# Modulation rows: weight units summed in pairs by ScalarE and GpSimd before TensorE reduces them

### What does this kernel compute?

```python
silu_c = jax.nn.silu(c)                                   # 1 x 1024
for i in range(DEPTH):                                    # 2 layers
    sh1, sc1, g1, sh2, sc2, g2 = jnp.split((silu_c @ ada_w[i] + ada_b[i])[:, None, :], 6, axis=-1)
    hl = rms_norm(x, norm_mix_pre[i]) * (1 + sc1) + sh1
    ...                                                   # mixer: mamba_mixer or conformer_mixer
    x = x + g1 * rms_norm(yl, norm_mix_post[i])
    hl = rms_norm(x, norm_ffn_pre[i]) * (1 + sc2) + sh2
    ...                                                   # mixture of experts
    x = x + g2 * rms_norm(fl, norm_ffn_post[i])
```

### What does the change do?

For the 36 units done in the loop, ScalarE multiplies the even unit of each pair in place by its column of silu(c) (one activation over 128 x 2048). GpSimd multiplies the odd unit by its own column and adds it to the even one, in four pieces of 512 columns, each addition after a wait for its own scaling. TensorE then does four matmuls for the pair, with a block of ones as the stationary operand. The first four units, ahead of the loop, are done as before. The middle pair's matmuls (`units(at + 2)`) move behind `outputs(g)`. ScalarE's scalings stand after `take_z(0)` (for the loop's first pair), after the SiLU of parts 0 and 1 of the next group, and between `take(g + 1, 2)` and `take(g + 1, 3)`.

```diff
@@ tensor
+            all_ones = c.cst[:, C_ONE:C_ONE + 32].unsqueeze(1)
...
             def units(n0):
 
+                if n0 >= FIRST_UNITS:
+                    r, k = n0 // KD, n0 % KD
+                    if k == 0:
+                        pe.wait_ge(ada_sb, r)
+                    pe.wait_ge(pair_summed, 4 * ((n0 - FIRST_UNITS) // 2 + 1))
+                    four(all_ones, ring[n0 % RING], 0, k == 0, k == KD - 2).then_inc(unit_done, 2)
+                    return
                 for n in (n0, n0 + 1):
                     r, k = n // KD, n % KD
                     if k == 0:
-                        pe.wait_ge(ada_sb, r) if r else pe.wait_ge(row_sb, 1)
+                        pe.wait_ge(row_sb, 1)
                     pe.wait_ge(rest_landed[n % RING], 16 * (n // RING) + 16)
                     four(b.ones, ring[n % RING], k, k == 0, k == KD - 1).then_inc(unit_done, 1)
...
+                outputs(g)
                 if busy:
                     units(at + 2)
-                outputs(g)
...
+        @block.gpsimd
+        def _(pool):
+            for n in range(FIRST_UNITS, UNITS, 2):
+                pool.wait_ge(rest_landed[(n + 1) % RING], 16 * ((n + 1) // RING) + 16)
+                pool.wait_ge(pair_scaled, (n - FIRST_UNITS) // 2 + 1)
+                for q in range(4):
+                    cols = slice(512 * q, 512 * q + 512)
+                    pool.tensor_scalar(ring[(n + 1) % RING][:, cols], ring[(n + 1) % RING][:, cols], b.scv[:, (n + 1) % KD, 0:1], None, ALU.mult).then_inc(unit_scaled, 1)
+                    pool.wait_ge(unit_scaled, 4 * ((n - FIRST_UNITS) // 2) + q + 1)
+                    add = pool.tensor_tensor(ring[n % RING][:, cols], ring[n % RING][:, cols], ring[(n + 1) % RING][:, cols], ALU.add)
+                    add.then_inc(pair_summed, 1)
...
@@ scalar
+            def scale_unit(n):
+
+                act.wait_ge(rest_landed[n % RING], 16 * (n // RING) + 16)
+                signal(act, act.activation(ring[n % RING], ring[n % RING], ACT.Copy, scale=b.scv[:, n % KD, 0:1]), pair_scaled, (n - FIRST_UNITS) // 2 + 1)
...
             take_z(0)
+            scale_unit(FIRST_UNITS)
 
             for g in range(G):
                 more = g + 1 < G
+                at = FIRST_UNITS + 6 * g
...
                 if more:
                     take(g + 1, 0)
                     silu(g + 1, 0)
+                    if at < UNITS:
+                        scale_unit(at + 2)
                     take(g + 1, 1)
                     silu(g + 1, 1)
+                    if at < UNITS:
+                        scale_unit(at + 4)
...
                 if more:
                     take(g + 1, 2)
+                    if at + 6 < UNITS:
+                        scale_unit(at + 6)
                     take(g + 1, 3)
                     silu(g + 1, 2)
```

More of the change, by code:

```diff
@@ L252, in ssd @@
     ssd_dve, ssd_act = c.sem("ssd_dve"), c.sem("ssd_act")
+    pair_scaled, unit_scaled, pair_summed = c.sem("pair_scaled"), c.sem("unit_scaled"), c.sem("pair_summed")
     ident = c.cst[:, C_ID:C_ID + P]
```

### What did one profiled run look like?

One profiled execution on the slowest core, in us unless ns is written; L12 is line 12 of the kernel. 1 busy time (PEld: TensorE's weight loads), 2 busy tenths in 40 slices (PEclk: granted clock), 3 DMA queues, 4 the chain that ended last, 5 costly groups with the idle time before them and its releaser, 6 DMA issues. The chain is left out here.

```text
span 1653.9 us, 19861 instructions
## 1 busy us (share of the span) xinstructions
PE 1504.6 (91%) x7570; PEld 787.0 (48%) x7570; DVE 663.3 (40%) x1322; ACT 413.3 (25%) x720; POOL 3.7 (0%) x6
## 2 busy tenths in 40 slices
PE   4999999999969799999989949996979999998994
PEld 2655565566444344444534418644434444453441
DVE  2677787778152122222222226735213222222222
ACT  4333333333031122222212211033112222222221
POOL 0000000000000000000000000000000000000000
PEclk9999999999989899999999979998989999999997
DMA  9766566645256799999999937408979999999993
GB/s 380 270 250 254 213 242 257 267 165 217 89 235 289 290 422 428 422 427 424 428 424 425 426 131 319 117 3 333 385 298 418 426 424 426 424 428 424 425 426 162
DMA packets 58201, 529.89 MB, mean 320 GB/s; under 512 B 6821, under 2 KB 10341, under 8 KB 15482
## 3 DMA queue, kind: packets, MB, share of 16 engines
q1 hardware_dynamic: 58106, 528.61, 78.1%
HBM read 526.45 MB, written 2.14 MB: 320 GB/s over the span
## 5 line engine op out<-in xcount | busy, mean ns | idle before, releaser
L1136 PE MATMUL pt<-gu,bc 128*32 128x512 f32 (+2 forms) x1408 | 295.4, 610 | 24.1 <-DMA gu<-in_gate_up 21.9
L388 PE MATMUL pa<-hT,gu 128*128 128x512 f32 (+1 forms) x512 | 198.3, 543 | 1.9 <-ACT hT L601 1.9
L1370 DVE TENSOR_REDUCE wsl<-pt 64x1 f32<-64x3 f32 (+2 forms) x128 | 20.2, 158 | 431.7 <-PE pt L1151 429.2
L1136 PEld LDWEIGHTS pt<-gu,bc 128*32 128x32 f32 (+2 forms) x1408 | 88.3, 127 | 184.1 <-issue 153.2
L1173 PE MATMUL pt<-dn,actT 128*64 128x512 f32 (+2 forms) x592 | 160.0, 597 | 0.0
L1388 DVE TENSOR_TENSOR ys<-pt,ys 128x512 fp32r<-128x512 f32 x108 | 74.7, 692 | 177.4 <-ACT ys L1230 177.4
L1136 PE MATMUL pt<-guy,bc 128*64 128x512 f32 (+2 forms) x320 | 141.3, 594 | 3.4 <-DMA guy<-in_gate_up 3.4
L1136 PE MATMUL pt<-gux,bc 128*64 128x512 f32 (+1 forms) x320 | 142.0, 595 | 0.0
L388 PEld LDWEIGHTS pa<-hT,gu 128*128 128x128 f32 x512 | 97.1, 191 | 91.2 <-issue 87.1
L1113 PE MATMUL pa<-ys,st 128*128 128x512 f32 x432 | 130.2, 424 | 2.9 <-DVE ys L1388 2.9
L1221 ACT ACTIVATE sg<-pt 128x256 f32<-128x256 f32 x54 | 20.8, 385 | 388.5 <-PE pt L1136 388.5
(11 more groups left out here) (342 smaller groups left out, 1715.5 us busy)
## 6 DMA issues: line engine op xcount, KB each, us to landing
gu<-in_gate_up SPq DMA_DIRECT2D x88, 2048.0 KB, 23.8
dn<-in_down SPq DMA_DIRECT2D x74, 1024.0 KB, 23.4
guy<-in_gate_up SPq DMA_DIRECT2D x20, 2048.0 KB, 22.5
gux<-in_gate_up SPq DMA_DIRECT2D x20, 2048.0 KB, 26.0
hT<-in_down SPq DMA_DIRECT2D x36, 1024.0 KB, 27.2
dn<-in_ada_rest SPq DMA_DIRECT2D x28, 1024.0 KB, 16.7
gu<-in_w_in SPq DMA_DIRECT2D x7, 3072.0 KB, 10.9
dny<-in_down SPq DMA_DIRECT2D x18, 1024.0 KB, 25.6
```

What stands on the lines that cost most here:

```text
L388: mm = pe.matmul(out[:, 0:2 * T - t0], w[:, k, :], c.hT[:, k, t0:2 * T], start=k == 0, stop=k == KD - 1)
L1136: mm = pe.matmul(pt[rows[i], 0, :], XT[:, k, rows[i]], m.gu[at % GU_SLOTS][:, 512 * k:512 * (k + 1)], start=k == 0, stop=k == KD - 1)
L1370: dve.tensor_reduce(m.wsl[rows, :], pieces[rows, i, :], AX.X, ALU.add).then_inc(wsl_ready, 1)
```

### How fast was the old version?

| | before |
|---|---|
| median of three runs (lowest to highest) | 1658.71 us (1656.41 to 1660.8) |
| the profiled execution's own time | 1656.04 us |
| its span in the trace | 1653.9 us |
| TensorE busy (PE) | 1504.6 us, 91% |
| VectorE busy (DVE) | 663.3 us, 40% |
| ScalarE busy (ACT) | 413.3 us, 25% |
| GpSimd busy (POOL) | 3.7 us, 0%, 6 instructions |
| mean rate of the DMA queues | 320 GB/s |
| landing of one 1 MB unit, median | 16.7 us |

### What happened to the run time?

| | before | after |
|---|---|---|
| median of four runs on one chip | 1658.86 us | 1733.57 us (1731.98 to 1736.15) |
| the profiled execution's span | 1653.9 us | 1729.9 us |
| iterations 0 to 5, first transposes to first transposes | 275.6 us | 354.5 us |
| TensorE busy in them | 274.3 us | 281.6 us |
| TensorE waiting in them, for GpSimd and for VectorE | 0 and 1.3 us | 57.2 and 15.8 us |

The account below looks back on a forecast made before the run. TensorE was taken as the limit before, the middle pair's chain after: 38.0 us + P, with P = 10, gives a 48 us period, 2.2 us more in six iterations, 13 us in all: about 1672 us, between 1650 and 1700.

Parts of the forecast that it names:

- TensorE is the limit of the iteration: In iteration 2 of the group loop TensorE works 45.8 us from transposes to transposes with no idle gap.
- the halved matmuls spare it 17 us: TensorE's weight-unit pairs: 0.96 us saved a pair, 2.9 us an iteration, 17 us over 18 pairs; unhindered period 42.9 us.
- The middle pair hangs on a chain: Next group's first SiLU ends 17.35 us after the transposes, then ScalarE's scaling 1.91, GpSimd's work, TensorE's last stretch 18.7 us.
- 38.0 us + P: Iteration period along the middle pair's chain, P being GpSimd's time; the period is the larger of this and 42.9 us.
- break-even: GpSimd's time on the middle pair at which the change neither gains nor loses: forecast at P = 7.8.
- P is about 10 us: GpSimd's four scalings (0.9 us each) and four additions (1.35 us each), 9 us, plus about 1 us for handovers and first wait.
- VectorE may slow GpSimd and be slowed: VectorE is busy through most of the iteration; if this raised GpSimd's time to P = 14, the kernel would take 1696 us.
- Only the period of the pairs changes: Six iterations lengthen by 2.2 us each, 13 us in all; TensorE's last stretch is 19.6 less 0.96, 18.7 us.

### Why was the prediction wrong?

The forecast was 1672 us, in a range of 1650 to 1700; the kernel took 1733.57 us. The direction was right, the size was not: 13 us were forecast and 75 measured.

**Main cause.** GpSimd works 11.6 to 15.7 us on a pair, and 12.9 to 13.5 us on each middle one. TensorE stands in its own order of work until that pair is summed; meanwhile GpSimd and VectorE slow each other, so that VectorE's results come late as well; and behind the waits TensorE runs at a lower clock. With the halved matmuls alone, no scaling and no addition, the kernel took 1641.7 us, and the full change 1733.6, so the helpers cost 92 us. The six iterations in which they work show where: with the same matmuls, TensorE waited 57.2 us for GpSimd instead of 0 and 15.8 us for VectorE instead of 3.4, and was busy 281.6 us instead of 258.8, at a granted clock of 0.88 instead of 1.00.

The wait and the slowing are each large. With every wait kept but GpSimd's work turned into memsets of its undisturbed length, which read nothing, the kernel took 1712.0 us, 70 more than with the halved matmuls alone. With TensorE and its weights left as before and the helpers' scalings and additions run beside it on zeros, it took 1709.8 us, 53.0 more than before. The two overlap: together they cost 92 us, less than the sum of 70 and 53. Neither run isolates its part. With memsets beside an unchanged TensorE that waits for none of them, the kernel still took 20.5 us more than before, and ScalarE's scalings are in all three.

Point by point:

- *TensorE is the limit of the iteration, and the halved matmuls spare it 17 us.* Right. With no helpers at all, and each pair's four matmuls done on one unit, the kernel took 1641.7 us, 15.4 us less than before, or 0.86 us a pair where 0.96 was forecast.
- *The middle pair hangs on a chain: the SiLU of the next group, ScalarE's scaling, GpSimd, then TensorE's last stretch; the period of an iteration is 38.0 us + P, GpSimd's time on a pair.* The mechanism was right. In iteration 2 of the six, TensorE waited 11.34 us for GpSimd's last addition. The sum had an omission: the middle pair's own matmuls, 0.96 us, come after GpSimd, so it should have said 38.9 + P, with break-even at 6.9 us.
- *P is about 10 us.* Mis-sized. It took the price of a scaling from a memset, counted once for each operand, 0.9 us. GpSimd's scaling of 512 columns took 1.56 us at its fastest and up to 2.0 us in this pair, beside VectorE; the estimate of an addition, 1.35 us, stood well against 1.26 us. So P is 11.7 us undisturbed (4 x 1.56 and 4 x 1.26, with 0.4 us of gaps), and 13.4 us as it ran. Yet with 38.9 + 13.4 the forecast's sum gives only 1698 us, 39 more than before and still inside its range.
- *VectorE may slow GpSimd and be slowed; at P = 14 the same sum gives 1696 us.* This is the step that failed and took the time out of the range: it put the collisions into P alone, and held the rest of the period fixed at 38 us. Of the 79 us by which the six iterations grew, 39 are in that sum and about 40 are not. VectorE's busy time in the six iterations rose from 209.4 to 260.4 us. Its four decay operations around the start of iteration 2 took 7.6 us instead of 4.9, and the SiLU that the chain hangs on ended 20.05 us after the iteration's first transposes, not 17.35.
- *Only the period of the pairs changes.* TensorE's stretch behind the wait grew from 19.6 to 21.95 us. In the 13.2 us that hold the wait its granted clock was 0.65, and in the 14.0 us behind it 0.84, between its levels of 1.2 and 2.4 GHz (0.5 and 1); it was 1.00 there before. The pair after the wait took 1.94 us, against 1.06 elsewhere, and the projections 11.81, against 10.48.

For iteration 2 these terms close: 20.05 + 2.20 + 13.43 + 21.95 = 57.6 us, where 17.35 + 1.91 + 10 + 18.7 = 48.0 was forecast. Of the 9.6 us between them, 3.4 are P, 2.7 the stretch ahead of the chain, 0.3 ScalarE and its handover, 1.0 the omission and 2.2 the slower clock. Iterations 0 and 4 were longer still, 64.6 and 63.6 us. There the middle pair ends a round of modulation rows, VectorE finishes that round late, and TensorE waits 5.85 and 5.42 us for it ahead of the next transposes, against 0.57 and 0.56 us before. In iteration 0 TensorE also waited 8.01 us for the first pair, on which GpSimd spent 15.7 us. The forecast had no such terms.

That the wait for GpSimd alone does not explain the time is shown by two runs. With the middle pair moved behind 10.5 us of projections, the waits for GpSimd fell from 57.2 to 19.5 us but only 13.7 us came back (1719.8 us), as the waits for VectorE rose from 15.8 to 35.8 us. With GpSimd's scalings put ahead of its wait for ScalarE, the same work with about half of the exposed chain, 34.0 us came back (1699.6 us), where 48 were expected from the chain alone.

The collisions follow the kinds of instruction. VectorE's SCALAR_TENSOR_TENSOR over 512 columns, with two inputs in SBUF, took 752 ns before, 988 ns beside GpSimd's scalings and additions, and 752 ns beside memsets. Its TENSOR_SCALAR over 256 columns took 353 ns before, 629 ns beside the scalings and additions, and 1154 ns beside memsets. The Trainium skill, "SBUF — State Buffer", section "Who interferes with whom", says that a VectorE instruction with two SBUF inputs contends with a GpSimd instruction that reads SBUF but not with one that only writes, and that `tensor_scalar` can take the shared pair of ports in its two-port mode. The 988 and 752 ns agree with the first, and the 1154 ns with the second, though no run shows in which mode it ran.

The Trainium skill, "GPSIMD Engine Reference", section 4.1, calls GpSimd roughly line-rate for operations with one input. These runs differ: the scaling, with one tensor input, took 1.56 us, longer than the addition of two at 1.26 us, and the measurement decides.

### What carries over to other kernels?

Price an engine's operation by that operation, not by another one that it ran, and when its result is awaited in another engine's order of work, count all pieces behind the last input. Before giving GpSimd elementwise work, ask what VectorE does in the same microseconds: here VectorE was busy for 35.5 of each 45.8 us, and work beside it that TensorE never waited for (ScalarE's scalings included) cost 53 us. Count also what the waits cost in clock: of the 92 us, 23 were the same matmuls busy longer. A gross gain of 0.86 us a pair on the limiting engine cannot pay for 13 us of work a pair on an engine that disturbs the next one in line.

### What did the runs show of the hardware?

- GpSimd over 128 x 512 float32: TENSOR_SCALAR with a column of scalars 1.56 us, TENSOR_TENSOR 1.26 us; a memset 1.60 us over 1800 columns. On zeros, beside a VectorE that was busy for 274.0 of 322.6 us, the means of the first two were 1.96 and 1.39 us.
- A GpSimd memset, which reads nothing, stretched VectorE's 128 x 256 TENSOR_SCALAR from 353 to 1154 ns and left its instructions with two inputs in SBUF alone (752 and 1225 ns, as before).
- Beside GpSimd's scalings and additions, VectorE's TENSOR_TENSOR over 128 x 512 with one input in PSUM kept its 0.69 us; with both in SBUF its means by line were 0.72 to 1.03 us, against 0.69 before.
- After a wait of 11.3 us TensorE ran below its full clock for the next pair and a part of the two projections, which cost 2.2 us on top of the wait (granted clock 0.65 in the 13.2 us with the wait, 0.84 in the 14.0 us behind it, 1.00 in the next 8.0 us). Over six iterations with such waits, the same matmuls were busy 281.6 us instead of 258.8.
